# Turning the output with plain fp32 transposes, the final norm's weights applied afterwards

## The edit

`pe_out` turns the blocks with transposes against the identity matrix. The final norm's weights come in as a new input `fgain_bc` of 128x2048, repeated on all partitions, which is loaded into the place of the diagonal matrices. VectorE evicts its slots with rstd and weights in one instruction; ScalarE evicts with rstd alone, and Pool multiplies these slots by the weights in the staging buffer. The third tile's slots are shared out 6 to ScalarE and 10 to VectorE, those of the others 8 and 8. The row's transfer now waits for Pool and VectorE.

```diff
@@ -30,6 +30,8 @@
 XBANKS = [0, 1, 2, 3, 5, 6]
 
 YBANKS = [6, 7] * 8 + [0, 1, 6, 7] * 8
+
+YSIDE = ["dve" if k % 2 or (k >= 32 and k % 8 == 6) else "act" for k in range(48)]
 YPREV = [max([j for j in range(k) if YBANKS[j] == YBANKS[k]], default=None) for k in range(48)]
 
 ADA = [x for k in range(8) for x in (8 + k, k)] + list(range(16, 72))
@@ -307,6 +309,7 @@
         self.w2d = din("w2d", [NFG, 128, 4096])
         self.w_in = din("w_in", [20, 128, 4096])
         self.w_out = din("w_out", [8, 128, 4096])
+        self.fgain_bc = din("fgain_bc", [128, D])
         self.biasT = din("biasT", [16, 128, 1280])
         self.identd = din("ident", [128, 128])
         self.yp = dout("yp", [512, D])
@@ -474,7 +477,7 @@
         self.fin = self.site("fin", [b16(T0 + k, 512) for k in range(4)], None, None, D)
         self.F2.fin, self.F2.fin_banks, self.F2.sites = self.fin, (4, 4, 4), ("s3", "s3", "p3")
         self.rstd4 = [f32(T0 + 10 + 0.125 * k, 4) for k in range(3)]
-        self.diag = f32(4, 2048).rearrange("p (c f) -> p c f", c=16)
+        self.fgain = f32(4, 2048)
         self.ostage = [f32(12 + 8 * k, 2048) for k in range(3)]
 
     def ffn(self, name, which, tiles, gkb, akb, weights, gk, mode, lead):
@@ -584,11 +587,13 @@
         for k in range(4):
             e.h.dma_start(out=self.xP2[k // 2][:, 4 * (k % 2):4 * (k % 2) + 4, :], in_=self.xpscr[:, 4 * k:4 * k + 4, :]).then_inc(
                 *S("xp_in%d" % k, True).up("p2"))
+        e.wait_ge(S("fu_mm"), ("f2", len(self.F2.units) - 3, 1))
+        e.h.dma_start(out=self.fgain, in_=self.fgain_bc).then_inc(*S("fg_in", True).up("all"))
         for t in range(3):
             dst = self.yp if t == 2 else self.ys
             for st in range(4):
                 k = 4 * t + st
-                e.wait_ge(S("y_ev_act"), (t, st, 2))
+                e.wait_ge(S("y_gain"), (t, st))
                 e.wait_ge(S("y_ev_dve"), (t, st, 3))
                 row = (0 if t == 2 else 512 * t) + 128 * st
                 e.h.dma_start(out=dst[row:row + 128, :], in_=self.ostage[k % 3]).then_inc(*S("y_out%d" % (k % 3), True).up(k))
@@ -684,6 +689,20 @@
         e.wait_ge(S("mo_mm"), self.mo_key(14))
         self.pool_wd(e, F, 1, None)
         run(self.pool_ffn(e, F, None))
+        for t in range(3):
+            self.pool_out(e, t)
+
+    def pool_out(self, e, t):
+
+        S = self.S
+        e.wait_ge(S("fg_in", True), "all")
+        for st in range(4):
+            o = self.ostage[(4 * t + st) % 3]
+            for q in range(4):
+                if YSIDE[16 * t + 4 * st + q] == "act":
+                    e.wait_ge(S("y_ev_act"), (t, st, q))
+                    i = e.h.tensor_tensor(o[:, q * 512:(q + 1) * 512], o[:, q * 512:(q + 1) * 512], self.fgain[:, q * 512:(q + 1) * 512], ALU.mult)
+            i.then_inc(*S("y_gain").up((t, st)))
 
     def mo_key(self, j):
 
@@ -770,7 +789,7 @@
             fg, t = F.units[u]
             if t != nt - 1:
                 continue
-            if what == "dn" and i == 15:
+            if what == "dn" and i == 15 and (fg + 2 < NFG or nxt is not None):
                 e.wait_ge(S("fd_mm"), (f, u, 15))
                 if fg + 2 < NFG:
                     self.pool_wd(e, F, fg + 2, None)
@@ -817,7 +836,7 @@
         for t in ("s0", "s1"):
             e.wait_ge(S("n_rstd"), ("s3", t))
         N = len(self.F2.units)
-        weave(self.pe_ffn(e, self.F2), (self.pe_out(e, 0), 16 * (N - 1) + 5, 0.6), (self.pe_out(e, 1), 16 * N + 6, 0.7))
+        weave(self.pe_ffn(e, self.F2), (self.pe_out(e, 0), 16 * (N - 1) + 6, 0.6), (self.pe_out(e, 1), 16 * N + 6, 0.7))
         run(self.pe_out(e, 2))
 
     def pe_x_in(self, e, ts):
@@ -1159,23 +1178,17 @@
 
     def pe_out(self, e, t):
 
-
         S = self.S
         T = self.F2.tiles[t]
-        if t == 0:
-            yield
-        e.wait_ge(S("diag"), "all")
         e.wait_ge(S("fd_acc"), ("f2", len(self.F2.units) - 3 + t, 15))
         for st in range(4):
             for q in range(4):
                 k = 16 * t + 4 * st + q
                 if YPREV[k] is not None:
                     pt, pr = divmod(YPREV[k], 16)
-                    e.wait_ge(S("y_ev_act" if YPREV[k] % 2 == 0 else "y_ev_dve"), (pt,) + divmod(pr, 4))
+                    e.wait_ge(S("y_ev_" + YSIDE[YPREV[k]]), (pt,) + divmod(pr, 4))
                 for r in range(4):
-                    c = 4 * q + r
-                    mm = e.h.matmul(self.bank(YBANKS[k])[:, r * 128:(r + 1) * 128], lhsT=T.x(c)[:, st * 128:(st + 1) * 128],
-                                    rhs=self.diag[:, c, :], start=True, stop=True)
+                    mm = e.h.transpose(self.bank(YBANKS[k])[:, r * 128:(r + 1) * 128], T.x(4 * q + r)[:, st * 128:(st + 1) * 128], self.ident)
                 mm.then_inc(*S("y_mm").up((t, st, q)))
                 yield
 
@@ -1203,7 +1216,7 @@
         weave(self.act_mixout(e, "P", [self.tp2], self.p3), (self.act_apply(e, self.s3, self.s2), 0, 1.9))
         N = len(self.F2.units)
         weave(self.act_ffn(e, self.F2), (self.act_apply(e, self.p3, [self.tp2]), 0, 1.5),
-              (self.act_out(e, 0), 16 * (N - 1) + 5, 0.6), (self.act_out(e, 1), 16 * N + 6, 0.7))
+              (self.act_out(e, 0), 16 * (N - 1) + 6, 0.6), (self.act_out(e, 1), 16 * N + 6, 0.7))
         run(self.act_out(e, 2))
 
     def act_norm1(self, e, t, ts):
@@ -1462,11 +1475,9 @@
 
     def act_out(self, e, t):
         S = self.S
-        if t == 0:
-            yield
         for st in range(4):
             for q in range(4):
-                if q % 2 == 0:
+                if YSIDE[16 * t + 4 * st + q] == "act":
                     self.out_place(e, t, st)
                     e.wait_ge(S("y_mm"), (t, st, q))
                     o = self.ostage[(4 * t + st) % 3]
@@ -1511,7 +1522,7 @@
         weave(self.dve_mixout(e, "P", [self.tp2]), (self.dve_apply(e, self.s3, self.s2), 0, 1.9))
         N = len(self.F2.units)
         weave(self.dve_ffn(e, self.F2), (self.dve_apply(e, self.p3, [self.tp2]), 0, 1.5),
-              (self.dve_out(e, 0), 16 * (N - 1) + 5, 0.6), (self.dve_out(e, 1), 16 * N + 6, 0.7))
+              (self.dve_out(e, 0), 16 * (N - 1) + 6, 0.6), (self.dve_out(e, 1), 16 * N + 6, 0.7))
         run(self.dve_out(e, 2))
 
     def dve_ada(self, e, j0, j1, after):
@@ -1754,20 +1765,16 @@
 
     def dve_out(self, e, t):
         S = self.S
-        if t == 0:
-            e.wait_ge(S("fu_mm"), ("f2", len(self.F2.units) - 3, 1))
-            for c in range(16):
-                i = e.h.tensor_scalar(self.diag[:, c, :], self.ident, self.gains_t[:, 3, c:c + 1], None, ALU.mult)
-            i.then_inc(*S("diag").up("all"))
-            yield
         for st in range(4):
             for q in range(4):
-                if q % 2:
+                if YSIDE[16 * t + 4 * st + q] == "dve":
                     self.out_place(e, t, st)
+                    e.wait_ge(S("fg_in", True), "all")
                     e.wait_ge(S("y_mm"), (t, st, q))
                     o = self.ostage[(4 * t + st) % 3]
-                    e.h.tensor_scalar(o[:, q * 512:(q + 1) * 512], self.bank(YBANKS[16 * t + 4 * st + q]),
-                                      self.rstd4[t][:, st:st + 1], None, ALU.mult).then_inc(*S("y_ev_dve").up((t, st, q)))
+                    e.h.scalar_tensor_tensor(o[:, q * 512:(q + 1) * 512], self.bank(YBANKS[16 * t + 4 * st + q]),
+                                             self.rstd4[t][:, st:st + 1], self.fgain[:, q * 512:(q + 1) * 512],
+                                             ALU.mult, ALU.mult).then_inc(*S("y_ev_dve").up((t, st, q)))
                 yield
 
 
@@ -1836,6 +1843,7 @@
         "w1g": _slabs(ffn1_w_gate[0], 128), "w1u": _slabs(ffn1_w_up[0], 128), "w1d": _row_slabs(ffn1_w_down[0]),
         "w2g": _slabs(ffn2_w_gate[0], 128), "w2u": _slabs(ffn2_w_up[0], 128), "w2d": _row_slabs(ffn2_w_down[0]),
         "w_in": _slabs(w_in[0], 256), "w_out": _slabs(w_out[0], 256),
+        "fgain_bc": np.ascontiguousarray(np.broadcast_to(np.asarray(final_norm, np.float32)[None, :], (128, D))),
         "ident": np.eye(128, dtype=np.float32),
     }
     rpb_l = np.asarray(rpb[0], np.float32)
```

## The program it belongs to

```python
# one layer; context and latent tokens, D_MODEL = 2048, D_FF = 5632
def rms_norm(x, g):
    xf = x.astype(jnp.float32)
    y = xf * lax.rsqrt(jnp.mean(xf * xf, axis=-1, keepdims=True) + EPS)
    return (y * g.astype(jnp.float32)).astype(x.dtype)

def swiglu_sublayer(x, g, w_gate, w_up, w_down, shift, scale, gate):
    h = rms_norm(x, g) * (1 + scale) + shift
    f = (jax.nn.silu(h @ w_gate) * (h @ w_up)) @ w_down
    return x + 0.5 * gate * f

# for the context tokens, and the same for the latent tokens:
x = swiglu_sublayer(x, ...ffn1...)
q, k, v, u, vg = mixer_inputs(x, ...)          # one projection
a  = attention(q, k, v)                        # context or neighbourhood attention
gm = spatial_gating(u, vg, ...)
x = mixer_output(x, a, gm, ...)
x = swiglu_sublayer(x, ...ffn2...)
y_prompt = rms_norm(x_ctx, final_norm)         # final_norm: (2048,)
y_sample = rms_norm(x_lat, final_norm)
```

## Where the time went without the edit

| | |
|---|---|
| time, median of 3 runs | 4332.13 us (4331.36 to 4338.32) |
| profiled execution, its own time | 4327.87 us |
| its span (slowest core; the cores take 4311.5 to 4326.3) | 4326.3 us |
| TensorE busy | 4026.1 us (93%) |
| VectorE busy | 2373.9 us (55%) |
| ScalarE busy | 880.6 us (20%) |
| GpSimd (Pool) busy | 244.3 us (6%) |

### One profiled run, no edit

The page is one execution under the profiler, slowest core; times in us unless marked ns, Lnnn a source line. Parts: engine busy times, 40 slices in busy tenths (PEclk is TensorE's granted clock), DMA queues, the critical chain, the costliest instruction groups (busy, mean ns, idle before and its releaser), DMA issues.

```text
span 4326.3 us, 66206 instructions; the slowest of 8 cores (4311.5 to 4326.3 us)
## 1 busy us (share of the span) xinstructions
PE 4026.1 (93%) x23504; PEld 2026.7 (47%) x23504; DVE 2373.9 (55%) x3650; ACT 880.6 (20%) x1383; POOL 244.3 (6%) x465
## 2 busy tenths in 40 slices
PE   4499999999999889699999898999999999999998
PEld 3255555555555458233333355444444444444446
DVE  1266666666666413166666723356666666666665
ACT  3300000000011422244443332440000000000004
POOL 0000000000000000000000000000000000000000
PEclk8699999999999999899999999999999999999999
DMA  9987777777632354576666779462323222332222
GB/s 201 168 145 121 124 117 115 119 124 121 106 64 43 115 102 79 106 134 116 124 117 120 133 153 173 104 129 49 54 45 59 49 50 49 57 51 49 49 40 118
DMA packets 97675, 431.76 MB, mean 100 GB/s; under 512 B 9936, under 2 KB 22480, under 8 KB 67280
## 3 DMA queue, kind: packets, MB, share of 16 engines
q0 software_dynamic: 66768, 343.44, 47.9%
q1 hardware_dynamic: 30592, 84.09, 5.8%
HBM read 735.25 MB, written 35.65 MB: 178 GB/s over the span
## 4 chain that ended last, share of the span: by engine, by line
PE 85%; DMA 8%; DVE 3%; issue 2%; ACT 2%; SPq 0%; DVEq 0%; ACTq 0%; POOLq 0%
PE ps L954 44%; PE ps L965 22%; PE ps L1032 4%; PE ps L1144 4%; PE ps L1035 3%; DMA arena<-w_ada 3%; PE ps L1005 2%; DMA arena<-xs 1%; PE ps L1071 1%; DMA arena<-biasT 1%; PE ps L859 1%; PE ps L1177 1%; PE ps L1058 1%; DMA sv<-arena 1%; DMA arena<-w1d 1%
## 5 line engine op out<-in xcount | busy, mean ns | idle before, releaser
L954 PE MATMUL ps<-arena 128*128 128x512 bf16 (+1 forms) x9856 | 2422.5, 365 | 72.8 <-ACT arena L1237 36.1
L1612 DVE SCALAR_TENSOR_TENSOR arena<-ps,arena 128x512 f32<-128x512 f32 (+1 forms) x2464 | 1751.4, 712 | 1082.9 <-PE ps L965 1056.7
L954 PEld LDWEIGHTS ps<-arena 128*128 128x128 bf16 x9856 | 948.5, 98 | 1098.0 <-issue 145.6
L965 PE MATMUL ps<-arena 128*128 128x512 bf16 (+1 forms) x4928 | 1392.0, 364 | 17.5 <-DVE arena L1598 8.0
L965 PEld LDWEIGHTS ps<-arena 128*128 128x128 bf16 x4928 | 462.9, 98 | 544.9 <-issue 42.8
L1284 ACT ACTIVATE arena<-ps 128x512 f32<-128x512 f32 (+1 forms) x308 | 174.4, 566 | 2276.5 <-PE ps L954 2272.5
L1035 PE MATMUL ps<-arena 128*128 128x256 bf16 x1920 | 213.1, 274 | 0.9 <-ACT arena L1327 0.8
L1390 ACT ACTIVATE arena<-ps 128x1024 bf16<-128x1024 f32 (+3 forms) x176 | 149.3, 848 | 256.3 <-PE ps L1058 255.8
L1035 PEld LDWEIGHTS ps<-arena 128*128 128x128 bf16 x1920 | 188.3, 98 | 24.2 <-issue 1.5
L1598 DVE TENSOR_TENSOR arena<-arena,ps 128x512 bf16<-128x512 f32 (+1 forms) x264 | 167.1, 633 | 36.2 <-PE ps L954 21.9
L1144 PE MATMUL ps<-arena 128*128 128x512 bf16 x768 | 178.9, 381 | 3.1 <-DMA arena<-w_out 1.9
(11 more groups left out here) (97 smaller groups left out, 1398.1 us busy)
## 6 DMA issues: line engine op xcount, KB each, us to landing
arena<-w_ada POOLq DMA_DIRECT2D x72, 1024.0 KB, 12.7
arena<-w1g POOLq DMA_DIRECT2D x88, 512.0 KB, 7.2
arena<-w1u POOLq DMA_DIRECT2D x88, 512.0 KB, 11.3
arena<-w1d POOLq DMA_DIRECT2D x44, 1024.0 KB, 10.3
arena<-w_in POOLq DMA_DIRECT2D x40, 1024.0 KB, 11.6
arena<-w2g POOLq DMA_DIRECT2D x44, 512.0 KB, 5.1
arena<-w2u POOLq DMA_DIRECT2D x44, 512.0 KB, 5.1
arena<-w2d POOLq DMA_DIRECT2D x22, 1024.0 KB, 8.7
```

What stands on the lines that cost most here:

```text
L954: mm = e.h.matmul(self.bank(bank, n), lhsT=slab[:, dc, :], rhs=T.h(dc), start=dc == 0, stop=dc == 15)
L965: mm = e.h.matmul(self.bank(2 + k % 2, n), lhsT=F.wd[fg % 2][:, fc, i * 128:(i + 1) * 128], rhs=F.actb[u % 3][:, fc, 0:n], start=fc == 0, ...
L1612: e.h.scalar_tensor_tensor(T.x(i), self.bank(2 + nd % 2, n), self.coef[:, T.s, F.gk, i:i + 1], T.x(i), ALU.mult, ALU.add).then_inc(*S("fd_ ...
```

## Timing with the edit

Run time stayed within half a per cent, down by 0.3%.

The time fell from 4332.13 to 4318.78 us (medians of five runs each; ratio 0.997, 95% interval 0.9958 to 0.9982, so 8 to 18 us less). The profiled execution of the changed kernel has a span of 4317.2 us on its slowest core (cores 4294.0 to 4317.2). The mean span of the eight cores fell from 4318.7 to 4303.6 us, by 15.1.

The account below looks back on a forecast made before the run. The prediction took TensorE to set the pace where the change acts. Savings of 7 and 4 us ahead of the tail, 5 in the tail and 1.5 from the diagonal's wait sum to 17.5 us, giving 4315 us, between 4309 and 4323.

Parts of the forecast that it names:

- the transposes: Turning of blocks on TensorE: one record a call in place of two, halving the turning, 192 x 0.113 = 21.7 us of work.
- The woven stretches: 4249 to 4303.6 us, ahead of the tail: 16 slots of 0.45 us save 7 us, 13 slots save 4.
- saturated stretch: 4249 to 4277 us, TensorE busy all 28.0 us: 16 slots of 0.45 us save 7 us.
- The diagonal: Building it costs some 2.5 us of TensorE's wait; the first rstd keeps about 1, so 1.5 us is saved.
- The tail: Last 22.7 us: TensorE's 17.2 us becomes about 12, held by VectorE's evictions and the transfers; saves 5 us.
- work beside the path: Pool's product, without a row in the profile, runs beside; only its last piece of a row could show.
- The three staging buffers: In the tail, transfers at a DMA share of 0.64 cannot run twice as fast through them; part of the 12 us.
- The way to a slower kernel: Pool over 2.5 us a product, holding staging buffers, slowing VectorE; eviction stalls down products; about 4345 us; chance of slower 0.02.

## Review

### Why the prediction was right, and where its sum was not

**The main cause: the transposes.** The kernel became faster because its fp32 transposes take TensorE half as long as the fp32 matmuls that they replace: a matmul of a 128x128 block is two records of 0.113 us in this trace, a transpose is one. In what follows, the first and last statistic are the first and last 128x1 product that TensorE makes for the final norm, the last turn is the last block that it turns, and numbers in us are means over the eight cores. With the transposes alone undone, everything else of the change kept, the stretch from the first statistic to the end went from 91.2 back to 106.35 us (106.2 before the change), and the kernel was as slow as before: ratio 0.9997 (0.9986 to 1.0008) where the change has 0.997 (0.9958 to 0.9982). The Trainium skill, page "FP8 and Floating Point Precision", section "TensorE Precision Notes", counts four passes for a true fp32 product; the trace shows records and not passes, and the two records are each as long as the transpose's one.

**Time and direction.** The forecast was 4315 us, between 4309 and 4323; it is 4318.78. The sum behind it was a saving of 17.5 us: 11 in the stretches where the turning is woven into the feed-forward, 1.5 from no longer building the diagonal matrices, 5 in the tail behind them. The profiles show 15.1 us.

**The woven stretches were right.** The forecast took 0.45 us off TensorE for each slot of four blocks: 7 us for the first tile, where TensorE was saturated, and 4 for the second, where a part was left to the chain of VectorE and ScalarE. From the first to the last statistic the kernel with matmuls by the identity takes 79.7 us and the changed kernel 68.4: 11.3 us. The two parts were less exact than their sum: from the first turn of the first tile to that of the second it is 33.6 us against 27.7, and from there to the last statistic 19.5 against 14.1, so about 6 and 5.4 us (cores 0, 5 and 6). The forecast also put 16 slots into its saturated stretch and 13 into the next, where the trace has 15 and 14; their sum is the same.

**The diagonal was sized too small.** Its building was said to cost 2.5 us of TensorE's wait, of which 1 would stay with the wait for the first rstd (the token's scale). With the matmuls kept and the building gone, the same stretch is 3.9 us shorter (83.6 against 79.7). Nothing of the 2.5 us stays, and TensorE does not idle before the first turn. On five of the eight cores the idle time had also been followed by a stretch at about half clock: the kernel before, on core 1 just ahead of the first slot and behind it (window, then busy us of PE, PEld, DVE, ACT and POOL, clock, DMA share, GB/s), has

```profile
4245.90:4248.50 2.60, 0.11 (x2) 0.04 (x1) 2.60 (x14) 1.85 (x4) 0.00 (x0) 1.00 0.00 0
4248.50:4252.00 3.50, 3.50 (x17) 2.33 (x18) 0.51 (x1) 1.32 (x2) 0.00 (x0) 0.53 0.00 0
```

and those five cores need 84.2 us for the stretch where the three that kept the full clock need 82.6. These 1.6 us are 1.0 in the mean of the eight; with the 2.5 us of idle time that leaves 0.4 of the 3.9 for which no run shows a cause.

**The tail was the step that failed.** It was said to shrink from 17.2 to about 12 us and to bring 5, held back by VectorE's evictions and the transfers. Up to the last turn it did: the stretch behind the last statistic went from 17.1 to 10.75 us. But from the last turn to the end it took 12.0 us and not 5.55, so the tail brought nothing. Of these 6.5 us, 4.0 are Pool's closing of the program (its DRAIN), which lasts until 9.3 us behind the end of Pool's last product: the program ended 0.2 us after the landing of its last row before the change, and 4.2 us after it now. The other 2.5 lie ahead of the landing of the last row, which comes 7.8 us behind the last turn and not 5.3: on core 1 the row is issued 2.4 us behind the last turn and not 1.2, after evictions that had waited for a staging buffer, and lands 5.2 us later and not 4.3. Up to that landing the tail did become 3.8 us shorter.

Before, Pool had long finished and its closing lay under the tail. The forecast counted Pool's products as work beside the path, of which only the last piece of a row could show. Two runs show the closing at the end: with Pool's products left out in the third tile the program ends 0.2 us after its last row lands, and 3.4 us earlier, and with four more products that no row waits for it ends 3.6 us later, while the last row lands within 0.4 us of where it did. The three staging buffers, which the forecast named, cost 2.0 us, and mostly through the closing: with a fourth one Pool finishes its products sooner, and the last row lands only 0.4 us earlier.

**The way to a slower kernel did not open.** The forecast's way there asked for over 2.5 us a product on Pool and for slower evictions on VectorE. A product took 1.27 us, and VectorE's eviction 0.747 us beside it.

The two errors lie on opposite sides, 2.4 us too little for the diagonal and 5 us too much for the tail. That the sum came out near is in part luck.

### What to carry to other kernels

Where fp32 data is only turned, a transpose costs half the records of a matmul with a diagonal or identity matrix (192 against 384 here, of 0.113 us each), and a weight along the free axis can ride on an eviction that VectorE does anyway. Before work is given to an engine that is idle at the end, look at the closing instructions of every engine: here Pool's last product must end over 9 us before the last row lands, or it sets the end, however small it is. A gain up to the last compute instruction is not a gain of the program until the stretch from there to the end has been measured too.

### What was not expected of the hardware

Pool's DRAIN at the end of the program lasts until about 9.3 us behind its last instruction, whatever that was: a mere wait in the kernel before, where Pool has no products (9.288 us), the products of the change (to 4316.7 from 4307.4) or four products more (to 4313.2 from 4303.9). The DRAINs of TensorE, ScalarE and VectorE took 0.7 to 2.9 us in the same traces. What Pool does in this time no run here shows.

TensorE's granted clock stayed at 1.00, the higher of its two levels, over the 11 us of the changed kernel's tail in which it ran nothing but transposes (9.1 us busy, with gaps of under 1 us). In the run without Pool's products in the third tile it waited 2.9 us on the slowest core for ScalarE's eviction, which itself waited for a staging buffer. The clock fell to 0.50, the lower level, and the next 16 transposes took 3.65 us where 16 take about 2.0. The windows there (busy us of PE, PEld, DVE, ACT and POOL, clock, DMA share, GB/s):

```profile
4293.80:4296.00 2.20, 2.03 (x16) 1.72 (x16) 1.34 (x3) 0.00 (x0) 0.00 (x0) 1.00 1.01 398
4296.00:4298.80 2.80, 0.00 (x0) 0.02 (x1) 0.80 (x2) 0.82 (x2) 0.00 (x0) 0.84 1.02 407
4298.80:4302.50 3.70, 3.65 (x16) 3.26 (x16) 2.11 (x3) 1.13 (x2) 0.00 (x0) 0.50 0.91 381
```

A gap of 2.5 us before the first slot had the same sequel in the kernel before, but on five cores of eight only. All eight ran the same instructions and had a gap of this length; what set the five apart, no run here shows.
